# The array's warm-up in 31 products of 32 columns instead of 9 of 128, in a transformer layer with 32 experts

**Profiler page.** How to read it: one execution, slowest core, us unless ns; L and a number is a source line. 1 busy time by engine, 2 the same in 40 slices (tenths; PEclk the granted TensorE clock), 3 DMA queues, 4 the chain that set the end, 5 groups by cost and what they waited for, 6 DMA issues and landing times.

```text
span 1053.9 us, 11929 instructions
## 1 busy us (share of the span) xinstructions
PE 1037.1 (98%) x4775; PEld 386.1 (37%) x4775; DVE 197.8 (19%) x500; ACT 143.0 (14%) x299; POOL 5.5 (1%) x23
## 2 busy tenths in 40 slices
PE   9999999999999999999999999999999999999997
PEld 5655543333333333333333333333333332333332
DVE  2162332111111111111111111111111111011111
ACT  2144431001111100100111111111110110001101
POOL 1000000000000000000000000000000000000000
PEclk9999999999999999999999999999999999999999
DMA  9964699999999999999999999999999999999997
GB/s 339 364 232 160 254 374 396 428 428 428 428 429 428 429 430 428 428 428 428 428 429 428 430 428 428 428 428 430 428 429 428 428 428 428 429 429 429 425 423 294
DMA packets 42026, 424.62 MB, mean 403 GB/s; under 512 B 6512, under 2 KB 7576, under 8 KB 16536
## 3 DMA queue, kind: packets, MB, share of 16 engines
q1 hardware_dynamic: 41848, 424.10, 96.1%
q10 hardware_dynamic: 160, 0.27, 0.1%
HBM read 423.31 MB, written 1.05 MB: 403 GB/s over the span
## 4 chain that ended last, share of the span: by engine, by line
PE 76%; SPq 16%; DMA 7%; issue 1%; ACT 0%; DVE 0%; POOL 0%; ACTq 0%; POOLq 0%
PE bank L1565 31%; PE bank L1601 16%; SPq L391 9%; PE bank L1175 7%; SPq L398 6%; DMA ring<-in_w_gate_up 5%; PE bank L1524 4%; PE bank L1484 4%; PE bank L1369 3%; PE bank L1422 2%; DMA ring<-in_w_down 2%; PE bank L1495 2%; PE bank L1585 1%; PE bank L1211 1%; PE bank L1576 1%
## 5 line engine op out<-in xcount | busy, mean ns | idle before, releaser
L1565 PE MATMUL bank<-ring,xe_t 128*64 128x512 f32 x2048 | 449.4, 594 | 8.2 <-DMA ring<-in_w_gate_up 7.6
L1565 PEld LDWEIGHTS bank<-ring,xe_t 128*64 128x64 f32 x2048 | 143.0, 137 | 311.0 <-issue 289.6
L1601 PE MATMUL bank<-ring,late 128*64 128x512 f32 x992 | 219.9, 595 | 0.1
L1601 PEld LDWEIGHTS bank<-ring,late 128*64 128x64 f32 x992 | 68.5, 137 | 127.3 <-issue 122.2
L1095 DVE TENSOR_SCALAR gate_c<-bank 128x512 f32<-128x512 f32 x32 | 22.1, 691 | 436.7 <-PE bank L1565 436.7
L775 ACT ACTIVATE s_sb<-bank 128x256 f32<-128x256 f32 x32 | 12.3, 383 | 459.5 <-PE bank L1576 459.5
L1175 PE MATMUL bank<-ring 128*128 128x512 f32 x160 | 72.0, 595 | 0.2 <-issue 0.2
L1524 PE MATMUL bank<-late,s_sb 64*128 64x512 f32 x256 | 63.6, 615 | 0.7 <-ACT late L791 0.7
L1484 PE MATMUL bank<-xres,pick 128*64 128x512 f32 x248 | 60.1, 605 | 0.0
L791 ACT ACTIVATE late<-bank 128x512 f32<-128x512 f32 x32 | 19.1, 597 | 228.2 <-PE bank L1601 228.2
L1093 DVE COPY row_of<-fold 128x64 f32 x31 | 6.0, 195 | 197.1 <-PE bank L1422 197.1
(11 more groups left out here) (210 smaller groups left out, 424.2 us busy)
## 6 DMA issues: line engine op xcount, KB each, us to landing
ring<-in_w_gate_up SPq DMA_DIRECT2D x124, 2048.0 KB, 35.9
ring<-in_w_down SPq DMA_DIRECT2D x59, 2048.0 KB, 32.9
ring<-in_w_in SPq DMA_DIRECT2D x5, 2048.0 KB, 14.7
ring<-in_w_gate_up SPq DMA_DIRECT2D x8, 1024.0 KB, 25.1
ring<-in_w_down SPq DMA_DIRECT2D x7, 1024.0 KB, 24.2
ring<-in_w_out SPq DMA_DIRECT2D x2, 2048.0 KB, 10.6
ring<-in_w_down SPq DMA_DIRECT2D x6, 512.0 KB, 24.0
ring<-in_attn_bias SPq DMA_DIRECT2D x1, 1536.0 KB, 17.8
```

Source lines behind the costliest of these rows:

```text
L1565: mm = pe.matmul(bank[h][c * CAP:(c + 1) * CAP, :], xe_t[:, k, :], w[:, k % RUN, at:at + BANK], start=False, stop=(k == KD - 1), skip_grou ...
L1601: mm = pe.matmul(dst[c * CAP:(c + 1) * CAP, :], turned[:, at:at + CAP], w[:, k % DRUN, c * BANK:(c + 1) * BANK], start=(k == 0), stop=(k = ...
```

**Starting point.**

| | before |
|---|---|
| median of 3 runs | 1055.46 us (1054.89 to 1055.58) |
| the profiled execution, its time / its span | 1055.73 us / 1053.9 us |
| TensorE matmuls busy | 1037.1 us, 98% of the span |
| TensorE weight loads busy | 386.1 us, 37% |
| VectorE, ScalarE busy | 197.8 us, 143.0 us |
| moved by DMA | 424.62 MB, mean 403 GB/s |
| instruction queues | 18 packets, 0.25 MB |
| chain that ended last | PE 76%, SPq 16%, DMA 7%, issue 1% |

**Reference program.**

```python
h = rmsnorm(x, norm1_g[l])
z = jnp.einsum('bsd,de->bse', h, w_in[l])
q_a, k_a, v_a, x_m, v_m, o_m, i_pre, f_pre = jnp.split(z, IN_SPLITS, axis=-1)
...
mixed = jnp.concatenate([attn, mlstm_out], axis=-1)
x = x + jnp.einsum('bse,ed->bsd', mixed, w_out[l])
x = x + moe_ffn(rmsnorm(x, norm2_g[l]), w_router[l], b_router[l], w_gate_up[l], b_gate_up[l],
                w_down[l], b_down[l])
...
# moe_ffn, for the tokens xb of one expert e
gu = jnp.dot(xb, w_gate_up[e]) + b_gate_up[e]
gate = jnp.minimum(gu[:, :D_FF], SWIGLU_LIMIT)
up = jnp.clip(gu[:, D_FF:], -SWIGLU_LIMIT, SWIGLU_LIMIT)
act = gate * jax.nn.sigmoid(SWIGLU_ALPHA * gate) * (up + 1.0)
return jnp.dot(act, w_down[e]) + b_down[e]
```

**Change tried.** WARM gives the number of products before and after the small transpose. It goes from (5, 4) to (16, 15), and each product takes 32 columns of the identity (NE is 32, P is 128) in place of 128. With four instructions to a product, 22 more products put 88 more instructions ahead of all that follows on TensorE.

```diff
-WARM = (5, 4)
+WARM = (16, 15)
...
             def keep_warm(n):
 
                 for _ in range(n):
-                    pe.matmul(bank[1][:, 0:P], ones[:, :], ident[:, :], start=True, stop=True)
+                    pe.matmul(bank[1][:, 0:NE], ones[:, :], ident[:, 0:NE], start=True, stop=True)
 
             pe.wait_ge(consts, 1)
             keep_warm(WARM[0])
```

**Outcome.** Change in run time: +0.98%.

The kernel got slower: 1065.56 us (median of 5 runs, 1065.10 to 1066.23) against 1055.40 us, a ratio of 1.0098 with a 95% interval of 1.0087 to 1.0110. The profiled execution took 1065.48 us with a span of 1063.8, against 1055.73 and 1053.9.

A forecast was written before the change was run, and what follows sets the result against it. The prediction took TensorE's own queue to bound the kernel where the change acts. A first projection 4.6 us later, absorbed by nothing behind it, added to 1055.5 gave 1060 us, range 1056.5 to 1067.5.

The forecast's parts named there:

- TensorE's queue bounds the start, and nothing behind absorbs a delay: At the kernel's start, warm-up products precede the transposes of x in TensorE's queue; a 4.6 us later projection moves the end equally.
- the three waits of 53.5 us: Weight stream that ends the kernel: waits on projections for ring slots that TensorE frees, cited as why a delay passes through.
- A thin product costs its weight loads, not its columns: Warm-up: each product is two matmuls with two 128x128 weight loads; 62 matmuls take at least 6.8 us, 13.6 at half pace.
- Likeliest is half pace up to about 8.4 us as before: 29 matmuls, then 33 at 0.11: Warm-up: the array's pace rises at about 8.4 us, so the 62 matmuls end near 12.0 us.
- the faster transposes that were counted on: First transposes of x, behind the warm-up: about 1.04 us instead of 1.83.
- the forecast of 4.6 us: First projection: begins near 13.2 us instead of 8.56, 4.6 us later.
- the sum of the prediction, 1060: Whole kernel: 1055.5 us plus the 4.6 us delay of the projection gives 1060.
- The case that was set aside: Warm-up: half pace until the projection, warm-up ending about 9 us later, time near 1067; no chance of its own given.
- Little to win from where the instruction blocks begin: Instruction blocks that begin sooner have little to win, as the page lays 1% of the chain to issue.
- The prediction's 6 us: Attention stage: shifted blocks save some 6 us of stalls, warm-up costs 2.5: 1052; chance of faster by over 0.2%: 0.06.

**Why the prediction was right in its direction and wrong in its size.**

The kernel became 10.2 us slower because the 62 matmuls of the longer warm-up were paced by loads of 128x128 weights at half pace, 0.218 us each (32 matmuls from 2.04 to 9.01 us; late in the kernel, at full pace, such a matmul takes 0.11), and the transposes of x stand behind them in TensorE's queue: they began at 15.63 instead of 6.54 us. The first projection, which began at half pace too, lost another 0.8 us. With the same 31 products on 32 columns of weights in place of 128, a matmul took 0.058 us and the kernel 1055.20 us, against 1055.34 for the kernel before beside it.

- **TensorE's queue bounds the start, and nothing behind absorbs a delay: right.** 9.85 us at the second transposes became 9.84 at the first expert's matmuls and 9.85 at the last accumulation. The weight stream, which waits for the ring slots that TensorE frees, moved along with it: the three waits of 53.5 us that the prediction named stayed as they were, and another wait on the projection's matmuls grew from 3.0 to 13.3 us. In the traces with other warm-ups 0.3 to 0.5 us of the delay was gone between the first expert's matmuls and the last accumulation (with 31 products of 128 columns, 4.96 became 4.51), so "nothing" holds to about half a microsecond.
- **A thin product costs its weight loads, not its columns: right.** Nine products of 32 columns took about as long as nine of 128 (ten matmuls in 2.27 against 2.43 us). The Trainium skill, in "TensorE: Matmul & The Clock Gate", section "LDWEIGHTS (loading the stationary operand)", says that the time of a load goes by the columns of the stationary side, 1/1.2 ns for each. By that a load of 128 columns is estimated at 107 ns. The trace agrees at full pace, with 0.22 us for two matmuls of 32 columns late in the kernel; at half pace it was 0.218 us for one, twice the estimate, and there the measurement decides. The fall to 0.058 us with 32 columns of weights agrees with its proportion.
- **"Likeliest is half pace up to about 8.4 us as before: 29 matmuls, then 33 at 0.11": this step failed.** It took the moment of the rise from a warm-up of wide products and gave it to one of thin products. The thin ones ran at half pace through all of 13.6 us, and the rise came near 19 us, in the first projection. That made 9.1 us of the warm-up where 5.5 were forecast (6.54 to 12.0), took away the faster transposes that were counted on (1.95 us instead of 1.04), and put 0.8 us on the projection, which the forecast of 4.6 us did not have. With 31 products of 128 columns the pace did rise between 7 and 8 us, the transposes took 1.04 us, and the kernel took 1060.26 us: the sum of the prediction, 1060, fits that kernel and not the one that was changed. There is one trace of each kernel, but all five times of the changed kernel lie between 1065.10 and 1066.23 us, so none came near the time that a rise as early as with the wide products brings, 5.3 us less. What it is about the thin products that left the pace at half, the runs don't show beyond this contrast.
- **The case that was set aside was the true one.** "If the thinner activity leaves the array at half pace until the projection", the prediction said, the warm-up ends about 9 us later and the time is near 1067. Measured were 9.1 us and 1065.56. The sum does not give 1067: 9 us on 1055.5 are 1064.5, and the 2.5 us on top have no term; what came on top was the projection's 0.8. The case was held for the less likely one without a row that showed a product of 32 columns before the pace had risen; the only ones in the profile before stand between 148.9 and 153.2 us, long after.
- **Little to win from where the instruction blocks begin: right, to about 1 us.** Between the second transposes and the first expert, with the attention stage in between, the delay stayed at 9.85 and 9.84 us, so nothing was saved there. (The prediction's 6 us for such a gain is not the 1% that it cites: 1% of the span of 1053.9 us is 10.5.) With as many instructions as after the change, the kernel took 1055.20 us with 32 columns of weights and 1060.26 with products of 128 columns; each needed the same 13 packets on the first instruction queue as the kernel after, at 1065.56, against 12 before. The second and third of these times follow the delay of the second transposes, 4.96 and 9.85 us. The first is 1.2 us below what the delay in its trace gives (1055.34 and 1.07 us), so a gain of that size from the blocks isn't excluded.

The Trainium skill, in "TensorE: Matmul & The Clock Gate", section "What's actually happening", says that the warm-up is a budget of time and not a number of matmuls. The thin products here don't bear that out: 62 matmuls, with one small transpose between them, filled the time from 2.04 to 15.63 us and left the pace where it was, and the measurement decides. Of the wide ones no run here tells time and number apart.

**What to carry to other kernels.**

Size a warm-up by the matmuls' distance in a trace and not by their columns: a float32 matmul with a fresh 128x128 weight load had a floor here that a narrower moving side (the columns that pass) didn't lower, 0.218 us at half pace. A warm-up that stands in the queue ahead of real work should end when that work's data is there (near 6.5 us here); what it ran past that moved the end of the kernel by nearly as much. And look in the trace whether the pace rises during a warm-up at all: here it rose within 6 us of products of 128 columns, and not in 13.6 us of products of 32.

**What was not expected of the hardware.**

- Keeping TensorE busy was not the same as raising its pace here. In the thin warm-up matmuls and weight loads both show busy in every whole microsecond from 3 to 8 us, and the pace stayed at half; it rose near 19 us, after the transposes and the first 512-column matmuls had run.
- The warm-up as a whole is worth little: without it the kernel took 1056.84 us, 1.5 us more than the 1055.34 of the kernel before beside it (0.3 to 2.3 by the interval of the ratio). The change lost nearly seven times of that.
- The granted clock reads 1.00 through the whole stretch in which a matmul of 128 columns takes 0.22 us, and in the one in which it takes 0.115 (both in the kernel with 31 products of 128 columns). The pace at the start of these kernels has to be read from the distance between matmuls.
